# One block for the second layer of the cores that own one tile, and the layer-input product from split half-precision parts

## The chip, the cores and the metric

The kernel runs on the 8 cores of one Trainium2 chip (trn2). Each core works alone on a share of its own; nothing is exchanged during the run. The metric is the time in microseconds (us) of the slowest core on the device, lower is better. TensorE is called PE below, VectorE DVE, ScalarE ACT, GpSimd POOL, and SyncE, which issues the transfers, SP.

## The reference

Two layers are applied to a prompt of 1024 tokens and to 64 tokens of a running stream. Width is 1024. Cut to what matters:

```python
u = rms_norm(h, norm_g) @ w_in                    # q, k, v, gate | indexer q, k, weights | retention q, k, v, gate
score = sum_heads(relu(q_idx . k_idx) * w_idx)    # per query, over all admissible keys
idx = top_k(score, 256)                           # the keys a query may see
attn = softmax(q . k[idx]) @ v[idx]               # 8 heads, 2 key/value heads
ret, state = retention(rotary(r_q), rotary(r_k), r_v, decay)
h = h + concat(attn * silu(a_gate), rms_norm(ret) * silu(r_gate)) @ w_out
h = h + sigmoid(rms_norm(h, ple_norm_g) @ ple_gate) * (p @ ple_proj)
```

The last line holds the layer-input product, `p @ ple_proj`: 256 inputs for each token, 1024 outputs.

## The kernel before, in words

The prompt has 8 tiles of 128 tokens. `ROLES` gives each core the tiles it computes in layer 0 and the tiles it owns in layer 1. Core 0 computes all 8 tiles and owns tile 7, core 1 computes 7 and owns tile 6, core 4 computes 6 and owns tile 5; these are the one-tile cores. Core 5 owns tiles 3 and 4, core 6 owns 0 to 2, core 2 has the running stream, two cores have nothing. Tile 7 sees all 1024 keys.

Each product with weights is made from half-precision parts: a float32 piece of 128x512 weights is loaded (SP, L340), ACT writes its high part (`high`, L345), and DVE (`low`, L352) or POOL (`low_pool`, L359 and L361) the low part. `projection` (L373) then issues 24 matmuls of 128x512 for one tile and one chunk of weights (8 slices of the contraction, three products each).

Layer 1 of a one-tile core has five stages, each a block of its own, at whose end the engines meet:

- a first stage, which gates the previous layer's output and makes keys and values of all tiles (unchanged by the diff);
- the scores: 8 heads, for each 4 matmuls (L1214), an ACT relu (L1130) and a DVE step that adds it with the head's weight (L1167, L1170). The projection of the index queries runs ahead of it, that of the attention queries behind it;
- queries and gate: projections `aq` and `ag` for the own tile, `aq` normed, split and transposed, both spilled to DRAM (L1429, L1434). `search_ranks` (L1281 to L1292) and `search_signs` (L1302) prepare the search;
- retention: for every tile the projections `rk` and `rv`, for the own tile also `rq` and `rg`. DVE multiplies with the decay (L1768), POOL rotates in five instructions (L1722 to L1730), PE makes the state's update `U` (L1872), and DVE adds it and decays the state (L1802, L1805). Beside it DVE runs the search for the 256th score in 31 rounds: a count over 1024 scores (L1335), and two small steps (L1339, L1341). `selection` (L1359 to L1373) marks the keys. It ends after the last round and ahead of the last tile's retention. Then come the own tile's products: `inner` (L1861), `o` (L1887, L1888), transposes (L1848, L1900);
- attention and the end: for each head QK (L2363), DVE adds the marks and takes the maximum (L2254), ACT the exponential (L2180), PE transposes 4 key tiles at a time (`P`, L2374), ACT and DVE write the parts (L2217, L2331), PE multiplies with the values (`V`, L2390). Two such groups make a head, 16 in all. After them `MIX` (L2268, L2284, L2289), `MT`, the two halves of the output product (`out0`, `out1`, 24 matmuls each), `NORM` (ACT L2195, POOL L2233 and L2235, DVE L2309), transposes `T0`, `T1` (L2421), the gate's two products (48 matmuls), and the last DVE steps (L2321, L2323).

An engine works its instructions in the order in which they are written. In the last stage that order is one list, `order`, that all engines walk through. Weights of a chunk are used once `split_to` says that all its pieces have both parts.

The layer-input product `pp0`, `pp1` (L2427) takes float32 operands: `PIN` (two buffers) and `WP`, which comes with one transfer of 1 MB a layer (L1643). It is made for every tile in layer 0, in the attention stage, and for the own tile in layer 1.

## Time and profile before

| what | us |
|---|---|
| median of 3 runs | 1128.35 (1127.87 to 1134.92) |
| the profiled execution's own time | 1131.52 |
| span of that execution, core 0 | 1129.3 |
| first stage of layer 1 ends, core 0 | about 892 |
| last DVE instruction, core 0 | starts at 1122.07, takes 0.69 |

The profile is of one execution on its slowest core. Times in it count from the first instruction of that core; the span ends with the last one. An instruction's row gives start, duration, engine, line, operation, output and input, and how many were merged. A bracket at its end tells how long the engine was idle before, and for whom it waited.

### The profile page before, as it was taken

Reading aid. Unit: us, or ns where it says so; the run is one execution under the profiler, and the core shown is the slowest. Engines: PE = TensorE matmul, PEld = TensorE weight load, DVE = VectorE, ACT = ScalarE, POOL = GpSimd, SP = SyncE. Lnnn points to the kernel's source line nnn. Section 1 sums busy time; section 2 is a strip of 40 time slices with the busy share of each in tenths; the row PEclk is TensorE's granted clock in tenths of the full one; section 3 lists DMA queues with packets and bytes.
Section 4 is the critical chain, followed back from the end, with each engine's and each line's share of the span. In section 5 each row is a group of like instructions: output and inputs, shape, how many; then the busy total and the mean of one; then the engine's idle time right before and its main releaser. Section 6 shows DMA issues by size and latency. Waiting matters only on the chain. (4 is left out here: it accounts for less than half of the span.)

```text
span 1129.3 us, 16236 instructions; the slowest of 8 cores (35.3 to 1129.3 us)
## 1 busy us (share of the span) xinstructions
PE 964.8 (85%) x5808; PEld 534.6 (47%) x5808; DVE 771.8 (68%) x1543; ACT 504.5 (45%) x958; POOL 351.7 (31%) x516
## 2 busy tenths in 40 slices
PE   4779888998999999688988888888999588996775
PEld 3544433444555555455555555444555234544542
DVE  3857877777987878477877765225665469995842
ACT  5727746961333333265556555223445351111741
POOL 1830004523444443352233222004444104323431
PEclk9989988999999999899999999899999698998887
DMA  6521112521000200152233222036342232121420
GB/s 204 170 84 57 57 56 75 161 73 38 19 10 10 84 1 1 37 178 71 81 104 118 80 97 91 38 96 209 128 132 79 68 111 66 38 74 39 158 90 21
DMA packets 52389, 93.28 MB, mean 83 GB/s; under 512 B 8400, under 2 KB 18128, under 8 KB 52048
## 3 DMA queue, kind: packets, MB, share of 16 engines
q1 hardware_dynamic: 51888, 92.11, 24.9%
q8 instruction: 47, 0.77, 0.3%
q14 instruction: 38, 0.31, 0.1%
q10 hardware_dynamic: 416, 0.09, 0.0%
HBM read 74.88 MB, written 17.30 MB: 82 GB/s over the span
## 5 line engine op out<-in xcount | busy, mean ns | idle before, releaser
L373 PE MATMUL PS<-W,H 128*128 128x512 f16 (+1 forms) x2856 | 638.4, 381 | 41.9 <-DVE U L1768 11.3
L373 PEld LDWEIGHTS PS<-W,H 128*128 128x128 f16 x2856 | 279.1, 99 | 354.6 <-issue 22.4
L1335 DVE TENSOR_SCALAR_CACHE_REDUCE KIT<-SC,cand,rank 128x384 bf16<-128x384 f32 (+4 forms) x155 | 149.0, 961 | 3.5
L345 ACT ACTIVATE W<-U,cols 128x512 f16<-128x512 f32 (+1 forms) x168 | 113.9, 708 | 17.0 <-DMA U<-w_chunks 11.8
L2331 DVE SCALAR_TENSOR_TENSOR U<-PS,U 128x512 f16<-128x512 f32 (+3 forms) x112 | 63.9, 574 | 62.2 <-ACT U L2217 61.7
L352 DVE SCALAR_TENSOR_TENSOR W<-U,cols,W 128x512 f16<-128x512 f32 (+1 forms) x110 | 90.3, 842 | 13.7 <-ACT W L345 13.6
L359 POOL TENSOR_SCALAR U<-U,cols 128x512 f32<-128x512 f32 (+1 forms) x62 | 50.4, 813 | 130.0 <-ACT W L345 128.3
L2217 ACT ACTIVATE U<-PS 128x512 f16<-128x512 f32 (+3 forms) x112 | 56.3, 504 | 75.5 <-PE PS L2374 75.3
L361 POOL TENSOR_TENSOR W<-U,W 128x512 f16<-128x512 f32 x64 | 80.2, 1254 | 5.3
L1722 POOL TENSOR_TENSOR U<-U,cosT 128x1024 f32<-128x1024 f32 (+1 forms) x16 | 30.1, 1880 | 166.2 <-DVE U L1768 166.2
L1683 ACT ACTIVATE U<-PS 128x512 f32<-128x512 f32 x16 | 9.6, 597 | 159.4 <-PE PS L373 156.2
L2374 PE MATMUL PS<-ident,KIT 128*128 128x128 f32 x352 | 61.7, 289 | 12.8 <-ACT KIT L2180 6.3
L1262 ACT ACTIVATE KIT<-SC,st 128x896 bf16<-128x896 f32 (+3 forms) x62 | 67.5, 1090 | 6.0 <-POOL st L1273 3.5
L2180 ACT ACTIVATE KIT<-KIT,st 128x1024 f32<-128x1024 f32 (+7 forms) x72 | 58.6, 813 | 7.5 <-DVE st L2262 7.5
L2254 DVE CUSTOM_DVE_ANT_0 KIT<-PS,SC 128x1024 f32<-128x1024 f32 (+7 forms) x72 | 57.6, 801 | 5.2 <-PE PS L2363 5.0
L2374 PEld LDWEIGHTS PS<-ident,KIT 128*128 128x128 f32 x352 | 44.8, 148 | 31.3 <-issue 14.6
L392 DVE SCALAR_TENSOR_TENSOR H<-PS,H 128x512 f16<-128x512 f32 x68 | 44.9, 684 | 21.0 <-ACT H L386 20.6
L2363 PE MATMUL PS<-KP,U 128*128 128x512 f16 (+3 forms) x224 | 56.0, 369 | 3.5 <-PEq L1635 3.4
L2390 PEld LDWEIGHTS PS<-V,U 128*128 128x128 f16 x1056 | 48.5, 102 | 16.2 <-DVE U L2284 5.2
L386 ACT ACTIVATE H<-PS 128x512 f16<-128x512 f32 x68 | 38.4, 594 | 39.4 <-PE PS L2421 27.7
L2390 PE MATMUL PS<-V,U 128*128 128x64 f16 x1056 | 52.5, 199 | 4.1 <-DVE U L2284 3.5
L1170 DVE SCALAR_TENSOR_TENSOR SC<-U,wi,SC 128x1024 f32<-128x1024 f32 (+5 forms) x49 | 48.8, 996 | 3.5 <-ACT U L1130 0.6
(189 smaller groups left out, 1217.1 us busy)
## 6 DMA issues: line engine op xcount, KB each, us to landing
U<-w_chunks SPq DMA_DIRECT2D x176, 256.0 KB, 3.3
U<-x_prompt SPq DMA_DIRECT2D x16, 512.0 KB, 4.5
p_spill<-U SPq DMA_DIRECT2D x8, 512.0 KB, 4.3
h_spill<-U SPq DMA_DIRECT2D x8, 512.0 KB, 2.8
U<-h_spill SPq DMA_DIRECT2D x8, 512.0 KB, 4.4
KIT<-p_spill SPq DMA_DIRECT2D x8, 512.0 KB, 5.4
U<-w_kvi SPq DMA_DIRECT2D x16, 164.0 KB, 4.4
q_spill<-U SPq DMA_DIRECT2D x9, 256.0 KB, 3.6
```

The costliest lines, as they stand in the source:

```text
L345: nc.scalar.activation(hi, stage, ACT.Copy, scale=gain).then_inc(S("whi"), 1)
L352: nc.vector.scalar_tensor_tensor(lo, stage, gain, hi, ALU.mult, ALU.subtract).then_inc(S("wlo"), 1)
L361: nc.gpsimd.tensor_tensor(lo, stage, hi, ALU.subtract).then_inc(S("wlo_pool"), 1)
L373: last = nc.tensor.matmul(b.ap[0:r, 0:w], H16[:, x, k, here], slot[:, y, k, 0:w], start=k == 0 and x + y == 0, stop=k == KT - 1 and x == 1)
L1262: nc.scalar.activation(SIGNS[:, 0:length(t)], source(k), ACT.Sign, bias=bound(k), accum_out=tally(k)).then_inc(S("tally"), 1)
L1335: nc.vector.tensor_scalar(MARKS[:, 0:length(t)], tile_scores(j), cand[:, j:j + 1].bitcast(f32), rank[:, j:j + 1], ALU.is_ge, ALU.add, accu ...
L2180: nc.scalar.activation(lg, lg, ACT.Exp, bias=NM[:, g % 4:g % 4 + 1], accum_out=DEN[:, 8 * (i % 2) + h:8 * (i % 2) + h + 1]).then_inc(S("pr ...
L2217: nc.scalar.activation(hi, src, ACT.Copy, scale=P_SCALE).then_inc(S("phi"), 1)
L2254: nc.vector.tensor_tensor_reduce(out=lg[:, a:a + w], in0=b.ap[:, 0:w], in1=bias, scale=HD ** -0.5 / (Q_SCALE * K_SCALE), scalar=-3e38, op0 ...
L2331: nc.vector.scalar_tensor_tensor(lo, src, P_SCALE, hi, ALU.mult, ALU.subtract).then_inc(b.freed, 1)
L2374: last = nc.tensor.transpose(b.ap[0:k, j * P:j * P + P], logits(g)[:, kt * P:kt * P + k], ident[:])
L2390: last = nc.tensor.matmul(o.ap[:, out], PT[m % 3][0:k, 512 * x + j * P:512 * x + j * P + P], V16[0:k, kt, y, at], start=kt == 0 and x + y ...
```

## The change

1. For layer 1 of the one-tile cores (`solo`) the four stages after the first become one block with one list `order`. The list first has `aq`, then the 8 heads of scores, each with a quarter (6 matmuls) of `rk0` or `rv0` behind it. Then 76 "atoms" follow: the 17 projections `rk1` to `rv7`, `ag`, `rq`, `rg` in quarters (68), with the steps that hang on them, and 8 more (`O` and the two layer-input products, `U` of the last tile, the transposes of the retention's output, and the four quarters of the output product that need only the retention's half). The 31 search rounds are spread over the first 52 atoms, the selection over the next 5. QK of the first three heads comes next, each with an atom. The 16 groups of attention have 14 atoms between them, and two atoms stand after `MIX`.
2. Query and gate stay in SBUF; their spills and reloads are gone. The residual is loaded inside the block, the output is written in two halves.
3. The weights' low parts in that block are shared half and half by POOL and DVE from the first piece on. Before, DVE had all of those of the scores, queries and retention stages.
4. For all cores and layers the layer-input weights become 4 pieces of 128x512 (`"PLE"`) that are split like the others, in the retention stage's list of layer 0. The input is split by ACT and DVE (`PIN`), and the product is 6 half-precision matmuls for each half instead of 2 in float32. `PIN` has one buffer.
5. QK in the new block has one buffer of PSUM (`rQ`), the projections have two banks (`rA`) in turn.

The search and selection functions are moved ahead, unchanged. The diff's core:

```diff
+                if c == "PLE":
+                    at = slice(512 * (k % 2), 512 * (k % 2) + 512)
+                    return stage, WP16[:, 0, k // 2, at], WP16[:, 1, k // 2, at], W_SCALE
...
+            solo = gated and n_own == 1
...
+            if solo:
...
+                later_loads = [3, 4, 7, 8, "PLE", 9, 10, 11]
+                load_piece, high, low, low_pool, split_to, n_pieces = splitter(layer, later_loads, stages, shared_from=0, every=2)
...
+                order += [("PJ", "aq", q) for q in range(4)]
+                order += [("IQ",), ("IQT",), ("IQC",), ("QSQ",), ("QSS",)]
+                beside = {1: [("QF",)], 2: [("QHI",)], 3: [("QLO",)], 4: [("DEC", 0), ("QT",)], 5: [("QTC",)]}
+                for h in range(IH):
+                    order += [("REL", h), ("PJ", "rk0" if h < 4 else "rv0", h % 4)] + beside.get(h, [])
+                    pieces_to(h)
+                order += [("RVC", 0), ("EDGE",), ("RANKS",), ("SIGNS",)]
...
+                for i in range(1, n_all):
+                    names += [f"rk{i}", f"rv{i}"] + {1: ["ag"], 2: ["rq"], last_tile: ["rg"]}.get(i, [])
...
+                        if i < last_tile:
+                            after(2, ("U", i))
+                            after(3, ("ST", i))
...
+                atom(("O",), ("OSQ",), ("MSS",), ("PP", 0))
+                atom(("PP", 1), ("M1",))
+                atom(("U", last_tile))
+                atom(("MTR",), ("MTRC",), ("ST", last_tile))
+                for e in range(2):
+                    for j in range(2):
+                        atom(("OUT", j, e))
...
+                SEARCHED, CHOSEN = len(atoms) * 52 // 76, len(atoms) * 57 // 76
...
+                        if used_atoms <= CHOSEN:
+                            pieces_to(IH + (ready_at["PLE"] - IH) * used_atoms // CHOSEN)
+                        elif used_atoms > OWN_DONE:
+                            pieces_to(ready_at["PLE"] + (n_pieces - ready_at["PLE"]) * (used_atoms - OWN_DONE) // (len(atoms) - OWN_DONE))
...
+                while used_atoms < CHOSEN:
+                    next_atom()
+                    rounds_to(BITS * used_atoms // SEARCHED)
...
+                for h in range(3):
+                    order.append(("QK", h))
+                    next_atom()
+                    order.append(("EXP", h))
...
+                    order.append(("V", h, n))
+                    for _ in range(left * (m + 1) // len(pairs) - left * m // len(pairs)):
+                        next_atom()
...
+                order += [("MIX",)]
+                while used_atoms < len(atoms):
+                    next_atom()
+                pieces_to(n_pieces)
+                order += [("MT",), ("MTC",)]
+                order += [("OUT", 0, 2), ("OUT", 0, 3), ("ADD", 0), ("OUT", 1, 2), ("OUT", 1, 3), ("ADD", 1), ("NORM",)]
+                order += [("T", 0), ("TC", 0), ("T", 1), ("TC", 1)]
+                order += [("GATE", 0), ("GATED", 0), ("GATE", 1), ("GATED", 1)]
+
+                rA, rT = Ring(bank[0:2], sems_b[0:2]), Ring(bank[2:4], sems_b[2:4])
+                rQ, rO, rU = Ring([PS[:, 2048:3072]], sems_c[4:5]), Ring(bank[6:7], sems_c[6:7]), Ring(bank[7:8], sems_c[7:8])
...
                         elif name[:2] == "pp":
-                            pe.wait_ge(s_wp, 16 * (layer + 1))
-                            pe.wait_ge(S(f"p_in{u % 2}"), 16 * (u // 2 + 1))
+                            pe.wait_ge(S("part_lo"), u + 1)
                             x = 512 * int(name[-1])
                             for k in range(2):
-                                last = nc.tensor.matmul(b.ap[0:r], PIN[u % 2][:, k * r:k * r + r], WP[:, k, x:x + 512], start=k == 0, stop=k == 1)
+                                for p, w in ((0, 0), (0, 1), (1, 0)):
+                                    last = nc.tensor.matmul(b.ap[0:r], PIN16[:, p, k * r:k * r + r], WP16[:, w, k, x:x + 512],
+                                                            start=k + p + w == 0, stop=k == 1 and p == 1)
```

## Rows read from the trace of the kernel before

**Rows 1.** Spans of the cores: core, span, mean granted clock

```profile
core 0: 1129.3 us, clock 0.946
core 1: 1015.3 us, clock 0.946
```

**Rows 2.** Windows: stretch, length, busy of PE, PEld, DVE, ACT, POOL; clock, DMA share, GB/s

```profile
892.00:913.00 21.00, 16.23 (x64) 6.65 (x64) 15.63 (x19) 14.24 (x18) 0.00 (x0) 0.78 0.31 101
931.00:1045.00 114.00, 99.25 (x484) 52.16 (x484) 98.01 (x189) 17.37 (x29) 37.32 (x42) 0.94 0.17 55
1030.00:1045.00 15.00, 8.43 (x44) 7.63 (x44) 6.07 (x9) 2.53 (x5) 1.91 (x3) 0.76 0.06 17
1045.00:1130.00 85.00, 58.32 (x404) 33.20 (x404) 41.80 (x66) 37.07 (x65) 25.67 (x27) 0.80 0.27 89
```

**Rows 3.** Timeline of DVE: first and last of search and selection, undisturbed steps between

```profile
929.76 1.21 DVE L1281 TENSOR_SCALAR_CACHE_REDUCE KIT<-SC 128x1024 bf16<-128x1024 f32 x1
...
1007.45 0.69 DVE L1805 TENSOR_TENSOR ST<-ST,decay 128x512 f32<-128x512 f32 x1
...
1009.62 0.16 DVE L1341 SCALAR_TENSOR_TENSOR cand<-step,cand 128x1 int32<-128x1 int32 x1
1009.82 1.34 DVE L1335 TENSOR_SCALAR_CACHE_REDUCE KIT<-SC,cand,rank 128x1024 bf16<-128x1024 f32 x1
...
1021.38 0.70 DVE L1373 TENSOR_SCALAR SC<-SC 128x1024 f32<-128x1024 f32 x1
```

**Rows 4.** Timelines of POOL and DVE: two pairs of instructions that overlap

```profile
983.00 0.73 POOL L1730 TENSOR_TENSOR U<-U 128x256 f32<-128x256 f32 x1
983.17 0.57 DVE L1341 SCALAR_TENSOR_TENSOR cand<-step,cand 128x1 int32<-128x1 int32 x1
...
1022.88 2.35 POOL L1722 TENSOR_TENSOR U<-U,cosT 128x1024 f32<-128x1024 f32 x1 [16.08 <-DVE U L1768]
...
1023.43 2.35 DVE L1805 TENSOR_TENSOR ST<-ST,decay 128x512 f32<-128x512 f32 x1
```

**Rows 5.** Groups by line from 889 to 1130: busy us, mean ns, idle before

```profile
L1335 DVE TENSOR_SCALAR_CACHE_REDUCE KIT<-SC,cand,rank 128x1024 bf16<-128x1024 f32 x31 | 41.2, 1329 | 0.4
L352 DVE SCALAR_TENSOR_TENSOR W<-U,cols,W 128x512 f16<-128x512 f32 x38 | 30.8, 832 | 9.0 <-ACT W L345 9.0
L361 POOL TENSOR_TENSOR W<-U,W 128x512 f16<-128x512 f32 x12 | 15.2, 1268 | 1.0
L1341 DVE SCALAR_TENSOR_TENSOR cand<-step,cand 128x1 int32<-128x1 int32 x31 | 10.7, 346 | 1.1
L1170 DVE SCALAR_TENSOR_TENSOR SC<-U,wi,SC 128x1024 f32<-128x1024 f32 x7 | 8.9, 1278 | 0.3 <-ACT U L1130 0.3
```

**Rows 6.** Timeline of PE: scores, projections, two groups of attention, the end

```profile
895.70 8.98 PE L1214 MATMUL PS<-KIT,U 128*128 128x512 f16 x28 [1.12 <-ACT U L1105]
...
988.38 10.52 PE L373 MATMUL PS<-W,H 128*128 128x512 f16 x48
...
1056.08 0.63 PE L2374 MATMUL PS<-ident,KIT 128*128 128x128 f32 x4
...
1058.61 0.63 PE L2374 MATMUL PS<-ident,KIT 128*128 128x128 f32 x4
...
1080.72 0.82 PE L2390 MATMUL PS<-V,U 128*128 128x64 f16 x12 [0.45 <-DVE U L2331]
...
1107.45 13.16 PE L373 MATMUL PS<-W,H 128*128 128x512 f16 x48 [1.46 <-DVE H L392]
```

**Rows 7.** Timeline of DVE after the last group of attention

```profile
1083.25 0.19 DVE L2268 RECIPROCAL st<-st 128x8 f32<-128x8 f32 x1
...
1102.32 1.64 DVE L2309 TENSOR_SCALAR U<-U,st 128x1024 f32<-128x1024 f32 x1
```

**Rows 8.** Layer-input products of both layers, and a stretch of layer 0

```profile
L2427 PE MATMUL PS<-WP,U x72: 592/592/1202, 486.9 to 1099.5; 128*128 128x512 f32 x72
...
320.00:360.00 40.00, 39.18 (x212) 21.55 (x211) 32.92 (x72) 17.70 (x32) 19.29 (x34) 1.00 0.02 8
```

More of the change, by code:

```diff
@@ L2031, in program @@
                 select_at(m)
+                if not deferred and m == max(len(pairs) - 4, 0):
+                    order.append(("PIN", n_own - 1))
                 if deferred:
@@ L2140, in _ @@
                             tile_in(what[1] + 2)
+                        elif what[0] == "PIN" and what[1] + 1 < n_own:
+                            layer_input_in(what[1] + 1)
                         elif what[:2] == ("TAKE", "pp1") and deferred:
```

907 lines of the change are left out of this document (764 added, 143 removed).

## The prediction

> **What bounds the kernel now.** I read the spans first: core 0 ends 114 us after the next one [rows 1], and the diff shortens or lengthens core 1 in the same way, so core 0 alone decides. Next the windows [rows 2]. On core 0 the four stages that become one block run from 892 to the end, 237 us. In the retention stage PE is busy 99 of 114 us and DVE 98; in its last 15 us, when the search is over, PE has 8.4 us at a clock of 0.76 and DVE 6.1, so nothing fills it. In the attention stage PE is busy 58 of 85 us and DVE 42. So there are two kinds of stretch: one where DVE is full, with the search, and two where a chain of small steps runs with both engines half empty. The reader is to see that PE's work would fit beside the chains.
>
> The DVE timeline gives the hard part: ranks, search and selection run from 929.76 to 1022.08, 92.3 us, nearly without a gap [rows 3]. Whatever PE does, attention can't begin before that chain has ended. From its end to the end of the last group of attention (1081.54, [rows 6]) are 59.5 us, from there to the gate's product 25.9 us, and from the gate's first matmul (1107.45) to the end of the span 21.9 us.
>
> **Part by part.** The sum is made against this execution's span.
>
> *Head, up to the ranks.* In the new block `aq` comes first: 24 matmuls. A projection at the full clock takes 10.52 / 48 = 0.219 us a matmul, 5.3 us in all, a quarter 1.31; after an idle stretch the score matmuls took 8.98 / 28 = 0.321 [rows 6], since the clock was 0.78 there [rows 2]. I take 0.321 for `aq`: 7.7 us, to 899.8. Transposes and their copy give 3.8 us until DVE can start on scores, 903.6. Then DVE has 8 score steps (7 at 1.28, L1170), 4 low parts (of 0.75 without disturbance) and four short steps for the query and the first decay, 13.7 us with overlaps of neighbours; PE has 8 x (0.9 + 1.31) = 17.7 us beside it. POOL, which was idle here (0.00 in [rows 2]), now has 4 low parts, a root and a rotation, some 13.7 us. What that costs DVE is the next item; I take 4.2 us. Ranks start at 921.7 instead of 929.8: **-8.1**, bounds -12.3 (no disturbance) and -2.
>
> *Search and selection.* The same 31 rounds and the same selection. The other DVE work in the phase hardly changes: before, 14 low parts, 8 decays (L1768), 6 state updates and the entry to a block (1.1 us); after, 14 low parts, 7 decays, 6 updates and the gate's step. That is -1.1 us.
>
> The difference is POOL. A DVE instruction with two operands from SBUF waits for the POOL instruction that is running: L1341 started 0.17 us after a POOL addition and took 0.57 instead of the 0.16 that it takes alone, ending just as that one did; L1805 took 2.35 instead of 0.69 beside a POOL multiplication of 2.35 that had begun 0.55 before it [rows 3, 4]. Counts (L1335) aren't disturbed: 1.34 with POOL idle [rows 3], 1.33 in the mean of all 31 [rows 5]. The 31 small steps lasted 10.7 us for 31 x 0.16 = 5.0 [rows 5], so the phase paid 5.7 us. POOL was then busy 35% of the time: 36 us in the window for 9 rotations, 4.0 each [rows 2], 7 of them within 80 us of rounds. Now POOL also makes 14 low parts of 1.95 us (the second instruction alone 1.27, [rows 5]): 28 + 27 = 55 us of 100, 55%. Exposed are 31 small steps, 14 low parts, 6 state updates and 5 steps of the selection, 56. What is left of a POOL instruction when another engine meets it is half its length, 0.47 us with the longer ones met more often: 56 x 0.55 x 0.47 = 14 us. That is 8.3 us more, and with the -1.1: **+7.2**, bounds 0 and +16 (each waits for all of one of 1.27 at a share of 0.3 more). The same exposure of 13 instructions, at 0.7 of the time, gives the 4.2 us of the head.
>
> The Trainium skill, in SBUF — State Buffer, section SBUF: two separate sides, calls this an exclusive lock: of a DVE instruction with two SBUF inputs and a POOL instruction that reads SBUF, the second to start waits for the whole of the first. [rows 4] agree, with 0.57 and 2.35. By that rule the score steps (L1170), which no row shows beside POOL, are exposed too; without it the head would be at its lower bound.
>
> PE in this phase has 57 quarters x 1.31 + 6 updates of 0.9 + 0.5 = 80.6 us, from 919.6 on; the search needs 99.5. So PE waits for DVE: `rk` of a tile wants the bank that L1768 frees. What is queued behind that wait is only the next projections, and 8 quarters of lead cover DVE's order. QK of head 0 is made early; QK of head 1 waits for its only buffer, thus for the end of the selection, at 921.7 + 99.5 = 1021.2.
>
> *From the selection to the last group.* Here the 15 us of the late retention stage, the block's end and the projections go beside attention. Three heads' QK, with two quarters between them, and the first exponential take 5.5 us. Then PE has: 8 heads of two transposed groups and two of values, with 5 QK, by the 2.53 us of one head with QK (1056.08 to 1058.61, [rows 6]) and 4 x 0.219 less without, 17.6 us; 8 quarters of `rv7` and `rg` 10.5; two quarters of the output product 2.6; the layer-input product 12 x 0.219 = 2.6; the own tile's small products, half of the 8.4 us at the low clock and a little more [rows 2], 5.5. Together 38.8 us. ACT has about 31 us there and DVE about 31, so PE is the bound; I add 8% for waits of one engine on another, 41.7 in round numbers. With the 5.5: 47.2 instead of 59.5, **-12.3**. Bounds: -17 (no waits) and +3 (the second rival).
>
> *From the last group to the gate.* The output product needs 24 matmuls behind the mix instead of 48: -5.3. The low parts that stood ahead of the reciprocal (1081.54 to 1083.25, [rows 7]) now come later: -1.7. No weights are left at `NORM`; L2309 took 1.64 beside POOL, and the same shape 0.70 alone [rows 3, 7], and its chain waited a little before it: -1.2. **-8.2**, bounds -9.5 and -5 (two quarters and 4 pieces stand between mix and transposes).
>
> *Gate and output.* The gate's 48 matmuls took 13.16 us after an idle PE [rows 6]; that idle stays. Half of the output leaves 5 us earlier: **-0.5**, bounds -3 (full clock, 10.5 us) and 0.
>
> *Layer 0.* One half of the layer-input product is recorded as 4 matmuls of 0.59 us [rows 8]. A half-precision matmul is recorded with 0.38 on the page and follows the one before after 0.219, 0.16 less; so I take 0.43 to 0.44 each, 1.75 us. Six of 0.219 are 1.3. 16 x 0.45 = 7.2 us less on PE, 85 to 90% busy there. Against it 8 splits of the input, 0.4 us each on ACT and on DVE, and 4 more pieces in the retention stage, where PE is busy 39.2 of 40 us [rows 8] and hides them but for the last tile. I take **-1.5**, bounds -7.2 and +8. The new `PIN` transfer on SP stands ahead of later weight loads, which run 5 pieces ahead; nothing waits. The spills that go were hidden too.
>
> Sum: -8.1 + 7.2 - 12.3 - 8.2 - 0.5 - 1.5 = **-23.4 us**. The execution's own time goes from 1131.52 to 1108.1. It lies 3.2 above the median of the runs, 1128.35, so for the median I forecast **1105.0**.
>
> **Rivals.**
>
> 1. *POOL costs DVE no more than before.* The order may put the low parts where DVE counts, and L1335 isn't disturbed. Then the head gains 4.2 more and the search 8.3: 1105.0 - 12.5 = 1092.5. For it: one small step in two escaped even now. Against: POOL's share rises from 35 to 55%.
>
> 2. *One order for all is too tight.* In the attention part every group is a chain PE, ACT, DVE, PE, and 14 atoms, single buffers of QK and POOL's roots hang in it. If the 1.1 us of ACT and DVE in each of 16 groups isn't covered, less the 8% I have: 16 x 1.1 - 3 = 15 us more, 1120. For it: in the present attention stage PE waits on DVE and ACT often, busy 58 of 85 us. Against: the atoms are just what PE would do meanwhile.
>
> 3. *Slower: PE falls to its lower clock level in the search.* PE is then busy 81 of 102 us, less than the 99 of 114 at 0.94 now [rows 2], in gaps at each `rk`. At 1.2 instead of 2.4 GHz its 80.6 us become 161, from 919.6 to 1081, and attention waits for PE: 60 us later, 1165. The time before is passed when PE needs 123 us or more after 921.7, which is when more than 55% of its work runs at the lower level. Against: 0.94 now, and a slower PE has fewer gaps.
>
> **How the numbers follow.** Forecast 0.46 (own range 1098 to 1113), first rival 0.22, second 0.18, third 0.07, anything else 0.07. A measurement of this kernel tells about 1%, 11.3 us, from no change: faster is below 1117.1. Faster: 0.46 + 0.22 + 0.05 + 0.04 = 0.77. Within 1%: 0.12 of the second rival and 0.02, 0.14. Slower: 0.07 + 0.02 = 0.09. The range goes from 1086, the first rival with the layer-0 gain in full, to 1123, the second with a little of the others' bounds: 1086 to 1123.
>
> **What would show it.** Right: ranks start near 922; the rounds and selection take about 100 us, the mean of L1341 is clearly over 0.35 us and L352 over 0.83; the last group of values ends near 1067 and the gate's first matmul is some 18 us later; PE at 0.9 or more over the search. Wrong: a search phase of 93 us (first rival), more than 55 us from selection to the last group (second), or a PE clock under 0.75 in the search and DVE waiting on L373 there (third).

## The result, and the profile after

The changed kernel takes 0.9888 of the time before, 95% interval 0.9857 to 0.9918: medians of 20 runs each are 1120.73 us (1113.04 to 1196.56) and 1133.38 us (1127.37 to 1176.41). That is some 12.6 us gained where 23.4 were forecast. The median lies 15.7 us above the predicted 1105.0, within the range; 5.0 of the 15.7 come from the kernel before, whose median is 1133.38 over 20 runs and was 1128.35 over the 3 that the forecast started from. Some executions, whatever the kernel, show a lower granted clock on the cores of one die or of both and take some per cent longer; the ratios leave them out, and since the profiles of `e_head_free` and `e_repeat` below are of such executions, their stages are not set beside the others.

The profiled execution after has an own time of 1117.33 us and a span of 1115.7. Its cores, as [rows 1]:

```profile
core 0: 1115.7 us, clock 0.952
core 1: 1003.0 us, clock 0.944
```

Core 0 still decides alone. Its windows, as [rows 2]: the head of the new block, search with selection, from the selection to the last group of values, from there to the gate, the end, and two short stretches (columns as there).

```profile
888.00:919.00 31.00, 28.91 (x132) 12.70 (x132) 19.56 (x20) 17.60 (x24) 14.58 (x11) 0.92 0.25 81
919.00:1016.70 97.70, 83.10 (x400) 40.57 (x400) 94.57 (x179) 20.98 (x35) 64.50 (x68) 0.96 0.29 86
1016.70:1068.30 51.60, 43.88 (x403) 28.60 (x404) 36.74 (x61) 32.65 (x57) 21.46 (x23) 0.94 0.23 79
1068.30:1094.30 26.00, 14.08 (x57) 6.34 (x54) 11.72 (x14) 7.71 (x12) 9.76 (x11) 0.81 0.21 69
1094.30:1115.70 21.40, 12.26 (x48) 4.97 (x48) 2.77 (x4) 1.19 (x2) 0.00 (x0) 0.82 0.09 29
...
1018.00:1023.40 5.40, 5.35 (x15) 1.97 (x16) 2.85 (x6) 2.48 (x4) 0.00 (x0) 0.56 0.00 0
1079.60:1087.20 7.60, 7.55 (x24) 2.82 (x24) 0.69 (x1) 0.00 (x0) 0.00 (x0) 0.70 0.00 0
```

The five long stretches are the terms of the prediction. Set beside before:

| stretch | before | forecast | after |
|---|---|---|---|
| up to the block's start | 892 | -1.5 | 888.0 (-4.0) |
| head, up to the ranks | 37.8 | 29.7 | 31.0 (-6.8) |
| search and selection | 92.3 | 99.5 | 97.7 (+5.4) |
| selection to the last group | 59.5 | 47.2 | 51.6 (-7.9) |
| last group to the gate | 25.9 | 17.7 | 26.0 (+0.1) |
| gate to the end | 21.8 | 21.3 | 21.4 (-0.4) |

One term is missing altogether: the tail, from the last group to the gate. The timelines of DVE and ACT there, as [rows 7]:

```profile
1067.70 1.65 DVE L357 SCALAR_TENSOR_TENSOR W<-U,cols,W 128x512 f16<-128x512 f32 x1
1069.67 0.77 DVE L357 SCALAR_TENSOR_TENSOR W<-U,cols,W 128x512 f16<-128x512 f32 x1 [0.33 <-ACT W L350]
1073.15 0.77 DVE L357 SCALAR_TENSOR_TENSOR W<-U,cols,W 128x512 f16<-128x512 f32 x1 [2.70 <-ACT W L350]
1073.84 0.19 DVE L1664 RECIPROCAL st<-st 128x8 f32<-128x8 f32 x1
...
1074.79 1.55 DVE L1669 TENSOR_TENSOR U<-U 128x512 f32<-128x512 f32 x1
1076.26 2.73 DVE L357 SCALAR_TENSOR_TENSOR W<-U,cols,W 128x512 f16<-128x512 f32 x2
```

```profile
1068.92 1.36 ACT L350 ACTIVATE W<-U,cols 128x512 f16<-128x512 f32 x2 [1.06 <-DMA U<-w_chunks]
1072.39 1.37 ACT L350 ACTIVATE W<-U,cols 128x512 f16<-128x512 f32 x2 [2.12 <-DMA U<-w_chunks]
```

The last values end at 1068.34. The reciprocal of `MIX` (L1664) comes 5.5 us later, since three low parts (L357) stand ahead of it in the one order; the third waits 2.70 us for ACT's high part, and ACT waits 2.12 us for the weights from DRAM. PE shows the rest, as [rows 6]:

```profile
1067.83 0.51 PE L1842 MATMUL PS<-V,SC 128*128 128x64 f16 x12
1068.18 4.05 PE L1709 MATMUL PS<-W,H 128*128 128x512 f16 x18
1076.39 0.66 PE L1717 MATMUL PS<-ident,U 128*128 128x128 f32 x4 [4.17 <-DVE U L1669]
1079.65 7.58 PE L1709 MATMUL PS<-W,H 128*128 128x512 f16 x24 [2.61 <-DVE H L397]
1090.92 1.91 PE L1717 MATMUL PS<-ident,U 128*128 128x128 f32 x8 [3.69 <-DVE U L1681]
1094.30 12.26 PE L1709 MATMUL PS<-W,H 128*128 128x512 f16 x48 [1.46 <-DVE H L397]
```

From the last value to the reciprocal it is 5.5 us instead of 1.7 (+3.8); from there to the transposes 2.6, as before; from the transposes to the output product 3.3 instead of 2.1 (+1.2, two low parts of 2.73 us are in the way); the product itself 7.6 instead of 10.5 (-2.9: half the matmuls, but at a granted clock of 0.70 after an idle PE); and from its end to the gate 7.1 instead of 9.1 (-2.0). Sum 0.1.

Why are the weights late? SP's queue, and POOL's timeline:

```profile
1048.87 18.14 SPq L345 DMA_DIRECT2D U<-w_chunks  x12
1067.81 0.40 SPq L1393 DMA_DIRECT2D new_state_ret_prompt<-ST  x1
1068.82 4.90 SPq L345 DMA_DIRECT2D U<-w_chunks  x5
```

```profile
1067.23 1.57 POOL L366 TENSOR_TENSOR W<-U,W 128x512 f16<-128x512 f32 x1
1068.78 1.13 POOL L364 TENSOR_SCALAR U<-U,cols 128x512 f32<-128x512 f32 x1
...
1076.98 1.47 POOL L366 TENSOR_TENSOR W<-U,W 128x512 f16<-128x512 f32 x1
```

Two theories offer themselves. A: the retention state's output stands in SP's queue ahead of the last five loads. B: `pieces_to` puts the last 24 of the 60 pieces into the last 12 atoms; POOL needs 2.1 us and more for every second one, a staging buffer is free only when it is done, and so the loads can't come faster. The rows fit B too: POOL's low part that began at 1067.23 ends at 1068.80, and the next load is issued at 1068.82.

The second stretch that cost more than nothing is the search. Groups on DVE from 919 to 1016.7, as [rows 5]:

```profile
L357 DVE SCALAR_TENSOR_TENSOR W<-U,cols,W 128x512 f16<-128x512 f32 x11 | 11.6, 1053 | 0.0
L1148 DVE SCALAR_TENSOR_TENSOR cand<-step,cand 128x1 int32<-128x1 int32 x31 | 10.8, 349 | 1.1
...
L1174 DVE TENSOR_TENSOR_SCAN KIT<-KIT 128x1024 f16<-128x1024 bf16 x1 | 3.1, 3115 | 0.0
```

and the score steps of the head, from the window 888 to 919:

```profile
L1586 DVE SCALAR_TENSOR_TENSOR SC<-U,wi,SC 128x1024 f32<-128x1024 f32 x7 | 12.3, 1763 | 1.8 <-ACT U L1445 1.7
```

The groups of before from 929.7 to 1022.1 that answer to the first and the last of these:

```profile
L352 DVE SCALAR_TENSOR_TENSOR W<-U,cols,W 128x512 f16<-128x512 f32 x11 | 7.8, 745 | 0.0
...
L1367 DVE TENSOR_TENSOR_SCAN KIT<-KIT 128x1024 f16<-128x1024 bf16 x1 | 2.3, 2292 | 0.0
```

The score steps took 1763 ns against 1278 before [rows 5], DVE's low parts in the search 1053 against 745, the scan 3.1 us against 2.3. But the 31 small steps, where the forecast put most of the cost, took 349 against 346 [rows 5].

### The profile page after: what moved, and what is told of

Read it like the earlier page. It is cut to its first block and busy times, and to the rows that moved or that the text cites. A ratio compares the mean times of both kernels' runs of the same rounds, so it can differ in the third digit from the quotient of the medians.

```text
span 1115.7 us, 16354 instructions; the slowest of 8 cores (32.9 to 1115.7 us)
## 1 busy us (share of the span) xinstructions
PE 947.9 (85%) x5844; PEld 525.8 (47%) x5844; DVE 777.7 (70%) x1541; ACT 512.6 (46%) x975; POOL 398.0 (36%) x556
## 5 line engine op out<-in xcount | busy, mean ns | idle before, releaser
L378 PE MATMUL PS<-W,H 128*128 128x512 f16 (+1 forms) x2280 | 507.1, 378 | 28.4 <-DVE U L2211 9.6
L1709 PE MATMUL PS<-W,H 128*128 128x512 f16 x576 | 139.2, 399 | 9.2 <-DVE H L397 5.1
L364 POOL TENSOR_SCALAR U<-U,cols 128x512 f32<-128x512 f32 (+1 forms) x76 | 62.9, 828 | 128.6 <-ACT W L350 126.3
L366 POOL TENSOR_TENSOR W<-U,W 128x512 f16<-128x512 f32 x80 | 101.7, 1272 | 6.7
L357 DVE SCALAR_TENSOR_TENSOR W<-U,cols,W 128x512 f16<-128x512 f32 (+1 forms) x96 | 86.2, 914 | 9.5 <-ACT W L350 9.3
L3035 DVE SCALAR_TENSOR_TENSOR U<-PS,U 128x512 f16<-128x512 f32 (+3 forms) x96 | 53.2, 555 | 50.7 <-ACT U L2914 49.8
L3082 PE MATMUL PS<-ident,KIT 128*128 128x128 f32 x288 | 50.1, 284 | 4.9 <-ACT KIT L2877 4.2
L2406 POOL TENSOR_TENSOR U<-U,cosT 128x1024 f32<-128x1024 f32 x8 | 18.8, 2356 | 89.4 <-DVE U L2452 89.4
L2877 ACT ACTIVATE KIT<-KIT,st 128x128 f32<-128x128 f32 (+7 forms) x64 | 49.4, 772 | 2.3 <-DVE st L2966 2.3
L2958 DVE CUSTOM_DVE_ANT_0 KIT<-PS,SC 128x128 f32<-128x128 f32 (+7 forms) x64 | 47.9, 749 | 2.4 <-PE PS L3071 2.2
L3071 PE MATMUL PS<-KP,U 128*128 128x512 f16 (+3 forms) x192 | 44.8, 347 | 1.9 <-PEq L2320 1.7
L3082 PEld LDWEIGHTS PS<-ident,KIT 128*128 128x128 f32 x288 | 36.7, 145 | 17.7 <-ACT KIT L2877 5.8
```

The lines of the kernel that those rows point to most:

```text
L357: nc.vector.scalar_tensor_tensor(lo, stage, gain, hi, ALU.mult, ALU.subtract).then_inc(S("wlo"), 1)
L364: nc.gpsimd.tensor_scalar(stage, stage, gain, 0.0, ALU.mult, ALU.add).then_inc(S("wscaled"), 1)
L366: nc.gpsimd.tensor_tensor(lo, stage, hi, ALU.subtract).then_inc(S("wlo_pool"), 1)
L378: last = nc.tensor.matmul(b.ap[0:r, 0:w], H16[:, x, k, here], slot[:, y, k, 0:w], start=k == 0 and x + y == 0, stop=k == KT - 1 and x == 1)
L1709: last = nc.tensor.matmul(b.ap, H16[:, x, k, here], slot[:, y, k, :], start=starts and k == ks[0] and x + y == 0, stop=stops and k == ks[- ...
L2877: nc.scalar.activation(lg, lg, ACT.Exp, bias=NM[:, g % 4:g % 4 + 1], accum_out=DEN[:, 8 * (i % 2) + h:8 * (i % 2) + h + 1]).then_inc(S("pr ...
```

## The experiments

Each ratio is to the kernel before. The stages of all profiles stand in one table behind the runs. "The block's start" is the first matmul of `aq`.

**The tail: `e_state_late`, `e_spread`, `e_spread_late`.** The first moves the state's output on SP:

```diff
-                            elif what == ("ST", last_tile):
+                            elif what[0] == "NORM":
                                 sp.wait_ge(B("state"), n_all + 1)
```

> The changed kernel, with one DMA moved: SyncE issues the output of the retention state at NORM, behind all loads of weights, and no longer ahead of the last five. In the trace of the changed kernel SyncE stood 1067.81 at this issue and issued the last five loads from 1068.82 on, and ScalarE waited for weights 1.06, 2.12, 0.81 and 0.50 us after it, while the last group of values ended at 1068.3 and the gate's first matmul came 26.0 us later. Theory A (the state's DMA on the queue makes the last weights late): the stretch from the last group to the gate falls from 26.0 to about 22, the kernel takes 3 to 4 us less than the changed kernel. Theory B (24 pieces bunched into the last 12 atoms, at the 2.1 us that GpSimd needs for every second one, make them late): at most 1 us, the stretch stays at 25 or more.

The second spreads the pieces:

```diff
-                        elif used_atoms > OWN_DONE:
-                            pieces_to(ready_at["PLE"] + (n_pieces - ready_at["PLE"]) * (used_atoms - OWN_DONE) // (len(atoms) - OWN_DONE))
+                        else:
+                            pieces_to(ready_at["PLE"] + (n_pieces - ready_at["PLE"]) * (used_atoms - CHOSEN) // (len(atoms) - CHOSEN))
```

> The changed kernel, with the last 24 pieces of weights spread evenly over the 19 atoms that follow the search, in place of the last 12 atoms. Theory A (the state's DMA on the queue): nothing changes in the tail, since that DMA stays where it was ahead of the last loads: 26 us from the last group of values to the gate, within 1 us of the changed kernel. Theory B (bunched pieces): the reciprocal of MIX follows the last group within 2 us, instead of 5.5; the stretch to the gate falls from 26.0 to 20 to 22 us; ScalarE's waits for DMA after 1058 go; the kernel is 4 to 6 us faster than the changed one, unless the pieces now stretch the part from the selection to the last group (51.6 us) by as much, which would be the rival that the attention part has no room for them.

> Both edits: the last 24 pieces spread over 19 atoms, and the output of the state issued at NORM. Theory B: as with the spread pieces alone, and no more than 1 us better. Theory A: the gain is that of the moved DMA alone. If both hold, the gains add: 20 us or less from the last group to the gate.

Measured: with the state late 26.1 us from the last group to the gate, theory A is out. With the pieces spread 19.1, with both 21.1: B holds for the wait ahead of the reciprocal, and the part ahead of it (51.1 and 51.0) isn't stretched. PE's timeline with the pieces spread:

```profile
1070.62 0.51 PE L1842 MATMUL PS<-V,SC 128*128 128x64 f16 x12
1070.97 4.05 PE L1709 MATMUL PS<-W,H 128*128 128x512 f16 x18
1075.55 0.66 PE L1717 MATMUL PS<-ident,U 128*128 128x128 f32 x4 [0.53 <-DVE U L1669]
1077.83 5.35 PE L1709 MATMUL PS<-W,H 128*128 128x512 f16 x24 [1.62 <-DVE H L397]
```

PE is idle 0.53 us ahead of the mix's transposes where it was 4.17, and the 24 matmuls take the 5.3 us of the forecast. The reciprocal came 1.9 us after the last value. That gap follows the pieces in every profile of the table below: 5.5 to 5.8 us where they stay bunched (3.5 where atoms were also moved, `e_early` and `e_fill`), 0.2 to 2.0 us where they are spread. The 5.35 us of the matmuls do not: of the nine profiles with spread pieces three have them, the other six 7.0 to 8.0. Two windows over these 24 matmuls, of the kernels with the pieces spread and with both edits, tell the two tails apart:

```profile
1077.80:1083.20 5.40, 5.35 (x24) 2.27 (x24) 0.69 (x1) 0.00 (x0) 0.38 (x1) 1.00 0.00 0
```

```profile
1078.20:1085.30 7.10, 7.04 (x24) 2.69 (x24) 0.69 (x1) 0.00 (x0) 0.00 (x0) 0.76 0.00 0
```

The same 24 matmuls take 1.7 us more in the second, at the lower clock; the two tails differ by 2.0. In time, both edits gave 0.9827 (0.9797 to 0.9857), the spread alone 0.9886 (0.984 to 0.9933), the moved output alone 0.9888 (0.9861 to 0.9915). The first lies below the changed kernel's 0.9888 (0.9857 to 0.9918), with intervals that just touch; the second isn't told from it by its ratio, only by its stages, so a gain in time of the spread alone is not shown.

**GpSimd's share: `e_short_pool`, `e_dve_lows`.** In the first, POOL's two instructions for a low part work on 16 of 512 columns in the first 36 pieces of the block, so this kernel leaves out most of those low parts:

```diff
+                if solo and chunks[:2] == [3, 4] and n < 36:
+                    stage, hi, lo = stage[:, 0:16], hi[:, 0:16], lo[:, 0:16]
                 nc.gpsimd.tensor_scalar(stage, stage, gain, 0.0, ALU.mult, ALU.add).then_inc(S("wscaled"), 1)
```

> The changed kernel, with GpSimd's two instructions for each low part of the first 36 pieces of the new block cut to 16 of 512 columns; this leaves out most of the low part of 18 pieces of weights. DVE, ScalarE, TensorE and the DMAs do the same work. It takes away most of what GpSimd holds in the head and the search and keeps everything else. Theory: VectorE's operations with two operands in SBUF wait for GpSimd's. Then the eight score steps (L1586, mean 1763 ns in the changed kernel, 1278 before) fall back to about 1280 ns, L1148 from 349 ns to under 300, L357 in the search from 1112 to 830, the head from 31.0 to about 28 us and search with selection from 97.7 to about 92. The kernel is 7 to 9 us faster than the changed one. Rival: GpSimd costs VectorE little and the head is held by the chain of small steps and the clock (aq took 7.82 us): less than 2 us in either part.

Its DVE groups from 923.8 to 1016.2, and the score steps of its head:

```profile
L357 DVE SCALAR_TENSOR_TENSOR W<-U,cols,W 128x512 f16<-128x512 f32 x11 | 10.4, 943 | 0.0
L1150 DVE SCALAR_TENSOR_TENSOR cand<-step,cand 128x1 int32<-128x1 int32 x31 | 8.5, 273 | 1.1
...
L1176 DVE TENSOR_TENSOR_SCAN KIT<-KIT 128x1024 f16<-128x1024 bf16 x1 | 2.3, 2292 | 0.0
```

```profile
L1588 DVE SCALAR_TENSOR_TENSOR SC<-U,wi,SC 128x1024 f32<-128x1024 f32 x7 | 10.4, 1487 | 2.4 <-ACT U L1447 2.4
```

Search and selection lasted 92.4 us, as before the change (92.3), the head 29.5. The kernel took 0.98 of the time (0.9776 to 0.9824), some 10 us less than the changed one, of which the stages show 5.3 + 1.5. So the price of POOL's low parts is shown: about 5.3 us in the search and 1.5 in the head. Of the 5.3, the 31 small steps (L1148 before the edit, L1150 here) give back 2.3 us, DVE's low parts 1.2, the scan 0.8. L357 and the score steps stayed above the expected 830 and 1280 ns; the root and the rotations are still on POOL.

> The changed kernel with all low parts of the first 36 pieces on VectorE, none on GpSimd: 18 more instructions of 0.75 us on VectorE (4 in the head, 14 in the search), and 36 fewer on GpSimd. With GpSimd's low parts cut to 16 columns the head fell from 31.0 to 29.5 us and the search with selection from 97.7 to 92.4. Theory (a low part on GpSimd costs VectorE some 0.4 us in waits, on VectorE it costs 0.75): head 29.5 + 3.0 = 32.5, search 92.4 + 10.5 = 102.9 us: 6 to 7 us slower than the changed kernel. Rival (what GpSimd takes is as much as VectorE would): within 2 us of the changed kernel.

With all 18 low parts on DVE (`shared_from=36` for `shared_from=0`) the search took 100.6 us and the head 31.7, the kernel 0.9942 (0.9904 to 0.998), 6 us more than the changed one; the two stages alone give 3.6 of them and stayed below the expected 102.9 and 32.5. A low part on POOL thus costs DVE 5.3 / 14 = 0.38 us of waits, on DVE (100.6 - 92.4) / 14 = 0.59. Sharing is right, but by these stages it saves a third, not all.

**The layer-input product: `e_product_alone`** (`solo = False`; all of part 4 of the change stays).

> The kernel before plus the half-precision layer-input product in both layers alone: the four stages of the second layer stay as they were. The prediction priced this part at -1.5 us in layer 0; the profile of the changed kernel began its block 4 us earlier than the stage began before (888.0 against 892). If the product is the cause of the 4 us, this kernel's retention stage begins at 888 to 889 too and it is 4 to 7 us faster than before (the product of the last stage also gets shorter, and lies beside the attention's end). Rival: the 4 us are the spread of single executions (the state-output run began at 889.0, the spread run at 890.0), the product is worth 1 to 3 us, and nearly all of the 12.6 us comes from the one order.

Ratio 0.9988 (0.996 to 1.0016): the product is worth 1.4 us, between 4.5 faster and 1.8 slower, and the rival fits better than the 4 to 7 us. The -4.0 ahead of the block can't be told from chance: in the profiles below, whose code up to there is the same, the block starts between 883.3 and 894.4, at 889.3 in the mean, and of the kernel before there is one profile (892). The profile of `e_product_alone` doesn't settle it: the first stage's last transposes begin at 881.19 there against 889.53 before, 8.3 us earlier, while its span is 3.9 us shorter.

**The head: `e_head_lean`, `e_head_spread`, `e_head_free`.** The lean head:

```diff
-                order += [("PJ", "aq", q) for q in range(4)]
-                order += [("IQ",), ("IQT",), ("IQC",), ("QSQ",), ("QSS",)]
+                order += [("PJ", "aq", 0), ("IQ",), ("IQT",), ("IQC",), ("PJ", "aq", 1)]
```

with the rest of `aq` and `rk0` in quarters behind the scores' products, and `rv0` as four atoms in the search.

> The changed kernel with another head: one quarter of the query product ahead of the index query's transposes, the other three and rk0 beside the scores, and rv0 moved into the search. In the head of the changed kernel VectorE stood idle 8.5 us for the scores' first operand, while TensorE did all 24 matmuls of aq at 0.33 us each. Theory (TensorE's chain sets the head, not VectorE's waits): VectorE's first score step comes 5 to 6 us earlier and the head falls from 31 to 23 to 25 us; the search keeps 97 to 99 us, as TensorE has 83 of 97.7 us there and gets 5.3 more; the kernel is 5 to 8 us faster than the changed one. Rival (with TensorE full in the search, what leaves the head comes back there or after the selection): the head is shorter but the sum of head, search and the part to the last group is within 2 us of 180.3.

> The leaner head, the last 24 pieces of weights spread over the atoms after the search, and the state's output at NORM. If the gains of the head (5 to 8 us) and of the tail (5 to 7) are of different stretches of the one chain they add: 10 to 15 us faster than the changed kernel, 0.975 to 0.98 of the kernel before. Rival: the spread pieces already take the room that the moved rv0 needs, and the gain is that of the spread alone, 0.983.

The lean head lasted 29.8 and 29.4 us: the expected 23 to 25 were wrong. By time it gave 0.9863 (0.981 to 0.9916), and with the pieces spread and the output moved 0.981 (0.9773 to 0.9848), which doesn't decide between the expected 0.975 to 0.98 and the rival's 0.983. Its PE timeline shows one wait:

```profile
909.18 1.03 PE L1755 MATMUL PS<-KIT,U 128*128 128x512 f16 x4
914.44 1.03 PE L1726 MATMUL PS<-U,SC 128*128 128x128 f16 x8 [4.23 <-DVE SC L1580]
915.26 1.91 PE L1755 MATMUL PS<-KIT,U 128*128 128x512 f16 x4
```

The last score product stood behind the transposes of the attention query, which waited 4.23 us for DVE. `e_head_free` puts `("QT",)` and `("QTC",)` into the search's atoms.

> The leaner head once more, with the transposes of the attention query and their copy moved behind the ranks. In the lean head of the last run VectorE's first score came at +8.0 us from the block's start, but the head still lasted 29.8 us: on TensorE the last head's score product stood behind the query's transposes, which waited 4.23 us for VectorE's low part (at +24.1), and so came at +24.9. Theory (that one wait made it): the head falls to 24 to 26 us, the search keeps 97 to 98, the part from the selection to the last group stays at 52 to 56 (as with the lean head, since rv0 now comes later), and the kernel is 2 to 5 us faster than the changed one. Rival (VectorE's and GpSimd's waits in the head hold it): 28 us or more.

Ratio 0.9885 (0.985 to 0.992), no gain over the changed kernel's; the head of the same code in four other runs was 28.3, 28.3, 29.3 and 29.5 us. So its rival holds. What those profiles show in the head is DVE: in `e_all` three score steps take 2.00, 2.18 and 2.29 us instead of 1.27, and the query's steps wait 1.53 us for POOL's root. No run takes these away from the free head.

**The start of attention: `e_early`, `e_early_spread`, `e_fill`, `e_fill_spread`.** PE was idle 8.25 us before the QK of head 1, and the transposes for the first values came 10.9 us after the selection's end at 1016.7:

```profile
1018.05 1.89 PE L1827 MATMUL PS<-KP,U 128*128 128x512 f16 x4 [8.25 <-DVE st L1653]
...
1027.64 0.63 PE L1834 MATMUL PS<-ident,KIT 128*128 128x128 f32 x4 [1.05 <-DVE SC L1660]
```

In between PE was slow: the window from 1018.0 to 1023.4 shows a granted clock of 0.56. These edits put more atoms ahead of it:

```diff
-                SEARCHED, CHOSEN = len(atoms) * 52 // 76, len(atoms) * 57 // 76
+                SEARCHED, CHOSEN = len(atoms) * 57 // 76, len(atoms) * 62 // 76
```

> The changed kernel with five more of the 76 atoms (quarters of projections and what follows them) ahead of the end of the search: the search's rounds spread over 57 atoms, not 52, the selection ends with atom 62, not 57. In the changed kernel TensorE stood idle 8.25 us before the QK product of head 1 at 1018.05, which waits for the end of the selection, and then ran the three QK at a low clock: the first pair of values came only 10.9 us after the selection, where the forecast had 5.5. Theory (the projections ran out too early): that idle time falls to 1 to 3 us, the first pair comes 8 to 9 us after the selection, five quarters fewer lie beside attention (6.5 us), the part from the selection to the last group falls from 51.6 to 43 to 46 us, the search keeps 97 to 98, and the kernel is 5 to 8 us faster than the changed one. Rival (attention is held by its own chain of exponentials and copies, not by the number of atoms): the part stays at 50 or more; then the tail, with more of the pieces bunched in fewer atoms, may get longer.

> The same five atoms earlier, together with the last 24 pieces spread over the atoms after the search and the state's output at NORM. If the two gains are of different stretches they add: 43 to 47 us from the selection to the last group, 19 to 21 from there to the gate, the kernel 11 to 14 us faster than the changed one. Rival: 24 pieces in 14 atoms are bunched again (2.1 us of GpSimd for every second one, 25 us for all) and the tail stays near 24 us.

and, for `e_fill` and `e_fill_spread`, 52 and 61.

> The changed kernel with four more atoms beside the selection, where its rounds stay as they were (spread over 52 of 76 atoms; the selection ends with atom 61, not 57). Theory (TensorE's stock runs out during the selection): TensorE's idle time before the QK of head 1 falls from 8.25 to 3 us or less, since four quarters are 5.3 us; the part from the selection to the last group falls by those 5.3 us, to 46 to 48, at an unchanged search of 97.7 to 99. Rival (the DVE steps of these atoms lengthen the selection by what attention gains): search and selection 101 or more, the sum of both parts within 1.5 us of 149.3. The tail stays at 24 to 26, so the kernel is 3 to 6 us faster than its repetition, or the same.

> The four atoms beside the selection, with the last 24 pieces spread and the state's output at NORM: the tail 19 to 22 us as with the spread alone (19.1 and 21.1), the part before it 46 to 48: 9 to 12 us faster than the changed kernel's repetition. Rival as for the four atoms alone: 5 to 7 us, the spread's gain only.

The theory fell in all four. The part to the last group did get shorter (50.5, 46.5, 47.7, 48.4), but search and selection grew by more (106.9, 105.3, 104.9, 105.0), and PE's idle time before QK was 9.4 us with five atoms moved and 8.2 with four. By time the first, second and fourth are not told to be faster than the changed kernel (0.9926, 0.9916, 0.9862); `e_fill` at 0.9851 (0.9818 to 0.9884) lies 3 us below the repetition's 0.9878, with intervals that overlap, and its stages sum to 227.9 against 227.7. In `e_early` DVE waited for PE's state update for 6.1 us at one time. In `e_fill` DVE's own work of the atoms (a decay, a state update, low parts that took 1.1 to 1.8 us) came between the selection's steps. PE's timeline of `e_fill`:

```profile
1018.57 1.46 PE L1709 MATMUL PS<-W,H 128*128 128x512 f16 x6
1028.18 1.89 PE L1827 MATMUL PS<-KP,U 128*128 128x512 f16 x4 [8.15 <-DVE st L1653]
```

An atom isn't PE work alone. PE runs ahead of DVE, waits at the one QK buffer all the same, and DVE gets the atom's steps into its fullest stretch.

**Repetition and the best version: `e_repeat`, `e_all`, `e_all_fill`, `e_all_again`, `e_free_spread`.**

> The changed kernel itself once more, in the same rounds as the three below. The block began at 888.0 us in its first profile, and between 883.3 and 894.4 in the profiles of variants whose code before the block is the same. If the -4 us of layer 0 is spread of single executions, the block begins anywhere in that interval here, while the terms within the block repeat within 0.5 us: head 31.0, search and selection 97.7, to the last group 51.6, to the gate 26.0, end 21.4. If it is the product's doing, the block begins within 1 us of 888.

Ratio 0.9878 (0.9843 to 0.9913): the result repeats. Its profile can't tell whether the stages do.

> All four edits: the head with nothing between the scores and the ranks, five more atoms ahead of the selection's end, the last 24 pieces spread, the state's output at NORM. If each acts on its own stretch: head 25, search 98, to the last group 46, to the gate 20, to the end 21.5: 210.5 us from the block's start near 889.5, thus a span near 1100 and 0.970 of the kernel before. Rival (TensorE is full once rv0 and five atoms are in the search): the search grows by what the head gives, and it ends at 0.975.

> The same with the lean head (28.3 us in the run with all four edits, against 31.0; there the search lasted 99.8 and the part to the last group 46.7). With rounds over 52 of 76 of the atoms: head 28.3, search 97 to 98, to the last group 46 to 48, to the gate 19.7 to 21, end 21.4: 213 to 216 us, 12 to 15 less than the changed kernel's 227.7, and 0.974 to 0.978 of the kernel before. Rival (rv0 and four atoms more are too much for TensorE beside the search): search and selection 101 or more, 0.98 or above.

> The free head (no transposes of the attention query between the scores and the ranks), the last 24 pieces spread, the state's output at NORM; no atoms moved ahead of the selection's end. If moving atoms buys nothing: head 28.3, search and selection 97.7 to 98.7, to the last group 51 to 53, to the gate 19 to 21, end 21.4: 218 to 222 us from the block's start, and the same time as the version with all four edits within its interval, 0.978 to 0.982. If the five atoms are worth 3 us or more once rv0 is in the search, this one is slower than the other by that.

> The version with all four edits once more. Its first profile had 28.3 + 99.8 + 46.7 + 19.7 + 21.1 = 215.5 us from the block's start at 886.9. If the terms repeat within 1.5 us in sum, it is the fastest of the versions, 0.977 to 0.981 of the kernel before.

The stages of all profiles that are used (us; the end, 20.7 to 22.1 in all, is left out of the table but in the sum):

| run | start | head | search | to last group | to gate | sum from the start | ratio |
|---|---|---|---|---|---|---|---|
| the changed kernel | 888.0 | 31.0 | 97.7 | 51.6 | 26.0 | 227.7 | 0.9888 |
| `e_state_late` | 889.0 | 31.4 | 97.6 | 52.0 | 26.1 | 228.3 | 0.9888 |
| `e_spread` | 890.0 | 31.4 | 98.7 | 51.1 | 19.1 | 221.7 | 0.9886 |
| `e_spread_late` | 889.6 | 31.3 | 98.7 | 51.0 | 21.1 | 223.9 | 0.9827 |
| `e_short_pool` | 894.4 | 29.5 | 92.4 | 51.6 | 26.2 | 220.6 | 0.98 |
| `e_dve_lows` | 883.3 | 31.7 | 100.6 | 51.6 | 26.1 | 231.1 | 0.9942 |
| `e_head_lean` | 890.4 | 29.8 | 97.6 | 56.2 | 24.4 | 228.5 | 0.9863 |
| `e_head_spread` | 893.7 | 29.4 | 97.6 | 52.4 | 20.8 | 221.2 | 0.981 |
| `e_early` | 892.6 | 31.4 | 106.9 | 50.5 | 23.9 | 234.7 | 0.9926 |
| `e_early_spread` | 887.7 | 31.5 | 105.3 | 46.5 | 23.0 | 228.0 | 0.9916 |
| `e_fill` | 890.9 | 31.1 | 104.9 | 47.7 | 23.6 | 227.9 | 0.9851 |
| `e_fill_spread` | 886.5 | 31.3 | 105.0 | 48.4 | 21.5 | 227.8 | 0.9862 |
| `e_all` | 886.9 | 28.3 | 99.8 | 46.7 | 19.7 | 215.5 | 0.9791 |
| `e_all_fill` | 889.6 | 29.3 | 101.2 | 48.5 | 23.6 | 223.8 | 0.9812 |
| `e_free_spread` | 886.1 | 28.3 | 97.2 | 55.2 | 18.4 | 221.2 | 0.9786 |
| `e_all_again` | 890.8 | 29.5 | 99.8 | 48.3 | 22.1 | 220.9 | 0.98 |

`e_free_spread` (free head, spread pieces, state late) took 0.9786 (0.9742 to 0.9829), median 1109.83 us, as was expected if moved atoms buy nothing; `e_all` and its repetition 0.9791 and 0.98 (0.9755 to 0.9845). They can't be told apart by time, so a gain of the moved atoms is not shown. By stages it is less plain than in the four runs above: from the ranks to the last group `e_free_spread` takes 152.4 us, with the atoms moved as well it is 146.5 and 148.1 (`e_all_fill` 149.7), and the tail takes 1.3 and 3.7 us of that back (5.2 there). `e_all` was expected at 0.970 and missed it, and its stages did not repeat within the expected 1.5 us: 215.5 and 220.9 of the same code. `e_all_fill` missed too: 0.9812 (0.9778 to 0.9846), with a search of 101.2 us, as its rival had it. All four intervals lie below the changed kernel's 0.9857 to 0.9918, that of `e_all` barely (0.9728 to 0.9853). The free head, the spread pieces and the moved output together are worth about as much as the change itself.

## Why the prediction was wrong

**The step that failed** is "from the last group to the gate", -8.2 forecast and 0.1 measured: 8.3 us of the 9.8 that the profile's sum (-13.6) lacks; the other misses (4.4 and 1.3 too little, 1.8 and 2.5 more than forecast) leave 1.5. The prediction wrote that the low parts ahead of the reciprocal "now come later" and took 1.7 us off for it. It had the rule in the diff (the pieces begin behind `OWN_DONE`) and didn't count: 24 pieces for 12 atoms, of which 12 pieces on POOL at 2.1 us make 25 us of POOL. The last of them ended at 1078.45, 1.2 us ahead of the output product. Three low parts stand ahead of the reciprocal, and the last waits for a load, so the term of -1.7 came out at +3.8. The bound it gave for this, -5, was too narrow for the same reason. Spreading the pieces shows it: that one edit brings the tail to 19.1 us, 6.9 less than in the changed kernel. Of these, 3.6 us lie ahead of the reciprocal, and all nine profiles with spread pieces show about as much or more. The other 3.2 (1.0 between transposes and product, 2.2 in the product's clock) came in this profile and not in that of `e_spread_late`. So a second term failed beside the first: -5.3 was forecast for 24 matmuls fewer and -2.9 came, at a granted clock of 0.70, and since these matmuls took 7.0 to 8.0 us in six of the nine profiles with spread pieces, what sets the clock there stays open. The 1.4 us between 19.1 and the forecast 17.7 are less than the spread between tails of the same order behind the mix (18.4, 19.1, 20.8, 21.1).

**From the selection to the last group**, -12.3 forecast, -7.9 measured: right in kind, 4.4 us too good. The prediction gave 5.5 us to the three QK and the first exponential. In the trace the first group of values needs transposes that start at 1027.64, 10.9 us after the selection's end at 1016.7; from there to 1068.3 are 40.7 us, and the prediction had 41.7. So the term for PE's work beside attention was good, its start was not. What is shown is the place (8.25 us of idle PE, then 5.4 us at a clock of 0.56); the remedy that was tried, more atoms ahead, doesn't work. A second QK buffer wasn't tried, so whether it would give the 5 us back is open.

**Head**, -8.1 forecast, -6.8 measured: right in kind and within its bounds. `aq` took 7.82 us (7.7 forecast). The seven score steps lost 7 x (1763 - 1278) ns = 3.4 us beside POOL, 1.9 of it to the low parts (1763 against 1487 ns), the rest beside the root and the rotation; 4.2 were forecast for the head. The Trainium skill (SBUF — State Buffer, section SBUF: two separate sides) has a DVE instruction with two SBUF inputs wait for the whole of the SBUF-reading POOL instruction that started ahead of it; the trace agrees within 0.2 us, with 2.17 us for the score step at 908.73 (shown below), 0.90 more than the 1.27 of the one before it, where 1.09 of POOL's instruction were left.

**Search and selection**, +7.2 forecast, +5.4 measured: near in sum, partly by luck, and wrong in where. The forecast was +8.3 for POOL's low parts and -1.1 for less work on DVE; the runs show 5.3 for the low parts and 0.1 for the rest (92.4 against 92.3 us). The prediction put 31 of its 56 exposed instructions in the small steps. Their mean is unchanged (349 against 346 ns), so the test that it named, "clearly over 0.35 us", failed. Two things cancel in it: in the new order, with POOL's low parts cut, the small steps take 273 ns, 2.3 us less in all than before the change, and the low parts put 2.3 us back. Against before, the growth sits in DVE's low parts, 3.4 us, and in the scan, 0.8 (3.12 against 2.29 us). Of the 3.4 only 1.2 go with POOL's low parts cut; the rest (943 against 745 ns) may come of the rotations, which no run took away.

**Layer 0**, -1.5 forecast: the product alone gave 1.4 us, with an interval of 4.5 faster to 1.8 slower. The -4.0 of the profile can't be told from chance. **Gate and output**, -0.5 and -0.4: right.

Some of the prediction's steps are added up loosely: 56 x 0.55 x 0.47 is 14.5 and not 14, 38.8 and 8% are 41.9 and not 41.7, and the head's terms give 921.5 and not 921.7. None of it changes the account.

The rivals: the first (POOL costs no more) is out, POOL's low parts cost 5.3 us in the search. The second (too tight an order) named 1120, the time that came, but that is luck and not its mechanism: it had waits in all 16 groups and more than 55 us up to the last of them. There were 51.6, of which the 16 groups took 40.7 where 41.7 were forecast, and the losses sit at attention's start and behind its end. The third (PE falls to its lower level in the search) is out: 0.96 there.

## What to carry to other kernels

When several stages become one order, lay the auxiliary work (here the conversion of weights) out against the rate of its slowest engine over the whole order, and look at what stands ahead of the first instruction of the closing chain on each engine. A unit that is moved to fill one engine's gap brings its steps on the others: moving projections ahead of an idle stretch of TensorE lengthened VectorE's search by more than it gave behind it in four versions, and gave no gain in time in the others. And a term measured in one execution can be a few us off by itself (the same code summed to 215.5 and 220.9 us), so a small edit is judged by several executions with that edit alone.

## What the runs showed of the hardware

- VectorE and GpSimd delay each other both ways. In the changed kernel's head, beside DVE's score steps, POOL's L364 took 1.86 us instead of 0.69, its L1518 1.71 instead of 1.27, and three of its four instructions on 128x256 (L1519, L1520, L1523) 1.7 instead of 0.73. The score step that began 0.11 us after a POOL instruction of 1.20 took 2.17 instead of 1.27:

```profile
906.68 1.86 POOL L364 TENSOR_SCALAR U<-U,cols 128x512 f32<-128x512 f32 x1 [1.90 <-ACT W L350]
908.62 1.20 POOL L366 TENSOR_TENSOR W<-U,W 128x512 f16<-128x512 f32 x1
911.59 1.71 POOL L1518 TENSOR_TENSOR U<-U,cosT 128x512 f32<-128x512 f32 x1 [1.76 <-DVE U L1607]
```

```profile
906.44 1.27 DVE L1586 SCALAR_TENSOR_TENSOR SC<-U,wi,SC 128x1024 f32<-128x1024 f32 x1
...
908.73 2.17 DVE L1586 SCALAR_TENSOR_TENSOR SC<-U,wi,SC 128x1024 f32<-128x1024 f32 x1
```

- PE's clock behind a short idle time isn't settled by that time alone. The 24 matmuls of the output product took 5.35 us behind 1.62, 2.35 and 2.88 us of idle PE, and about 7.0 us behind 2.35 and 2.60 (all with the pieces spread).
- The same code up to the block took 883.3 to 894.4 us in the 16 profiles of the table, about 1% of the span. The changed kernel's head and search repeat within 0.5 and 1.1 us where nothing in them was changed, the free head within 1.2.
